# The residual stream kept channel by token through two output projections and a gate, with token factors applied afterwards

**Profile.** One profiled execution on the slowest core, in us unless ns is written; L12 is line 12 of the kernel. 1 busy time (PEld: TensorE's weight loads), 2 busy tenths in 40 slices (PEclk: granted clock), 3 DMA queues, 4 the chain that ended last, 5 costly groups with the idle time before them and its releaser, 6 DMA issues.

```text
span 1293.1 us, 18912 instructions
## 1 busy us (share of the span) xinstructions
PE 1277.0 (99%) x6818; PEld 1096.1 (85%) x6818; DVE 770.7 (60%) x1529; ACT 572.1 (44%) x1144; POOL 515.1 (40%) x709
## 2 busy tenths in 40 slices
PE   9999999999999999999999999999999999999997
PEld 8888889999998888888888888888889998888885
DVE  7444545555555335345478899968887776154234
ACT  8422145454455123124245566586566664033122
POOL 1631044554543744334420433231356654554200
PEclk9999999999999999999999999999999999999999
DMA  6232532121111532224232333242222202422122
GB/s 211 76 114 82 124 113 69 47 74 50 58 33 48 182 101 66 63 81 129 76 90 58 92 97 100 88 131 94 94 82 83 74 18 90 151 90 66 53 65 90
DMA packets 90284, 113.22 MB, mean 88 GB/s; under 512 B 10320, under 2 KB 52560, under 8 KB 90192
## 3 DMA queue, kind: packets, MB, share of 16 engines
q1 hardware_dynamic: 90192, 112.00, 28.3%
HBM read 81.04 MB, written 27.79 MB: 84 GB/s over the span
## 4 chain that ended last, share of the span: by engine, by line
PE 95%; DVE 2%; ACT 2%; issue 1%; POOL 1%; POOLq 0%; ACTq 0%; DVEq 0%
PE psum L1863 27%; PE psum L1865 27%; PE psum L1864 27%; PE psum L2076 5%; PE psum L2060 3%; PE psum L2044 2%; PE psum L1903 2%; PE psum L1914 1%; PE psum L1984 1%; ACT act_hi L1298 0%; PE psum L1884 0%; ACT p L1462 0%; PE psum L1945 0%; POOL small L1268 0%; DVE act_lo L1496 0%
## 5 line engine op out<-in xcount | busy, mean ns | idle before, releaser
L1863 PE MATMUL psum<-ring_hi,act_lo 128*128 128x512 f32 x816 | 321.9, 395 | 0.7 <-DVE act_lo L1851 0.7
L1865 PE MATMUL psum<-ring_hi,act_hi 128*128 128x512 f32 x816 | 318.9, 391 | 0.0
L1864 PE MATMUL psum<-ring_lo,act_hi 128*128 128x512 f32 x816 | 318.7, 391 | 0.0
L1249 POOL CAST ring_hi<-raw 128x512 fp32r<-128x512 f32 x120 | 78.5, 654 | 339.2 <-DMA raw<-in_dsa_w_in 173.8
L1496 DVE TENSOR_TENSOR act_lo<-psum,act_hi 128x512 fp32r<-128x512 f32 (+3 forms) x276 | 155.8, 594 | 63.6 <-ACT act_hi L1298 37.2
L1863 PEld LDWEIGHTS psum<-ring_hi,act_lo 128*128 128x128 f32 x816 | 154.0, 189 | 32.7 <-DVE act_lo L1851 1.4
L1865 PEld LDWEIGHTS psum<-ring_hi,act_hi 128*128 128x128 f32 x816 | 153.8, 188 | 32.2
L1864 PEld LDWEIGHTS psum<-ring_lo,act_hi 128*128 128x128 f32 x816 | 153.9, 189 | 31.0
L1298 ACT ACTIVATE act_hi<-psum 128x512 fp32r<-128x512 f32 (+1 forms) x244 | 114.8, 511 | 143.9 <-PE psum L2076 73.6
L1252 POOL TENSOR_TENSOR ring_lo<-raw,ring_hi 128x512 fp32r<-128x512 f32 x120 | 170.5, 1421 | 9.7
L1268 POOL TENSOR_TENSOR small<-small 128x1 f32<-128x1 f32 x128 | 70.7, 553 | 167.1 <-ACT p L1462 110.3
(11 more groups left out here) (278 smaller groups left out, 2409.8 us busy)
## 6 DMA issues: line engine op xcount, KB each, us to landing
raw<-in_dsa_w_in SPq DMA_DIRECT2D x48, 256.0 KB, 3.1
gz<-z_scratch SPq DMA_DIRECT2D x16, 512.0 KB, 3.4
raw<-in_ple_w_gate SPq DMA_DIRECT2D x32, 256.0 KB, 3.1
raw<-in_mla_w_in SPq DMA_DIRECT2D x19, 256.0 KB, 2.9
xr<-in_x_t SPq DMA_DIRECT2D x16, 256.0 KB, 6.8
z_scratch<-gz SPq DMA_DIRECT2D x16, 256.0 KB, 2.0
raw<-in_mla_w_out SPq DMA_DIRECT2D x16, 256.0 KB, 3.3
p<-in_x SPq DMA_DIRECT2D x16, 256.0 KB, 3.1
```

The lines of the kernel that those rows point to most:

```text
L1249: last = nc.gpsimd.tensor_copy(dst, src[:, c0:c0 + cols])
L1863: nc.tensor.matmul(dst, lhs(1), rhs(0), start=start, stop=False)
L1864: nc.tensor.matmul(dst, lhs(0), rhs(1), start=False, stop=False)
L1865: return nc.tensor.matmul(dst, lhs(0), rhs(0), start=False, stop=stop)
```

**Old kernel.**

- time, median of 3: 1294.73 us
- span of the profiled execution: 1293.1 us
- TensorE matmul busy: 1277.0 us (99%), 6818 instructions
- VectorE busy: 770.7 us (60%)
- ScalarE busy: 572.1 us (44%)
- GpSimd busy: 515.1 us (40%)
- chain that ended last: TensorE 95%, VectorE 2%, ScalarE 2%
- granted TensorE clock, 40 slices: 9 tenths or more in all
- DMA: 88 GB/s mean

**Computes.**

```python
for i in range(DEPTH):                       # 2 layers
    h = rmsnorm(x, norm_in[i])               # over the 1024 channels of a token
    y = mla_branch(h, ...) if i % 2 == 0 else dsa_branch(h, ...)   # ends in (o * silu(z)) @ w_out
    x = x + y
    gate = sigmoid(rmsnorm(x, ple_norm[i]) @ ple_w_gate[i])
    x = x + (p[i] @ ple_w_proj[i]) * gate    # p[i]: 1024 x 256
return rmsnorm(x, final_norm)
```

**Modification.** The residual stream stays channel by token (`xr` as 8 channel blocks x 1024 tokens) through both output projections and layer 0's gate. Their jobs are now 16 (channel block, token half) jobs, with the weights stationary and the activations moving, as many matmuls as before. The norm's gain is a per-partition scale at the split into parts (`x_cut`). The token factor is applied afterwards: layer 0's gate result is multiplied by a row of factors (VectorE) ahead of the sigmoid; in layer 1 the sigmoid takes it as its scale; layer 1's input is multiplied by the row before its split (`x_norm`). Squares are made by ScalarE per unit and added up by GpSimd (`sq_unit`), summed over partitions by 4 matmuls of one column (`sums`), and spread over partitions by a diagonal matrix and two matmuls (`dg`, `rb`). Layer 1's gate and the final norm still work token by channel: `x_turn` turns the stream there, 8 transposes per tile. `norm_a` and `norm_b` are gone. `sums` occurs 6 times, the half-wide `rb` 4 times. At the start of layer 1 the second token half's key job moves behind the second query job.

```diff
+    def next_input(half, units, rb, act_free):
+        x_norm(half, units[:2], rb)
+        for k, d in enumerate(units):
+            x_cut(half, [d], "in1", act_free, ready="xn")
+            x_norm(half, units[k + 2:k + 3], rb)
...
+    def gate0():
...
+            if k in (14, 15):
+                next_input(0, list(range(4 * (k - 14), 4 * (k - 13))), row_at["next0"], end[0])
+            s = proj(0, gj + j, k, ["gr"], {"gr": 1, "sg": 1}, half=half, m=m, slot=k % 2, rb=row_at[half],
+                     wait_add=now["xadd"] - 1, parts=cut_lo[half])
...
+            saved[(half, n)] = add("save_x", {"x2_st": 1}, n=n, half=half, ready=q.after["xadd"]).after["x2_st"]
+            sq_unit(n, half)
...
+            if k == 12:
+                sums(0)
+            if k == 13:
+                row_at["next0"] = row_out(0)
...
-    fk = [key_job(1, 0, 0).after["fk"]]
-    norm_b(last_rows[0], 0, last_rows[1])
+    fk = [key_job(1, 0, 0, parts=cut_lo[0]).after["fk"]]
+    sums(1)
+    cs = add("cs_load", {"cs_ld": 1}, read=now["xsum"])
...
     qi_job(FULL)
     kv_weights(2, 3)
-    fk.append(key_job(1, 0, 1).after["fk"])
+    rb = row_out(1)
+    read_by["G"] = ("rb", now["rb"])
+    next_input(1, list(range(KD)), rb, gate_end[1])
+    qi_job(FULL + 1)
+    kv_weights(4)
+    fk.append(key_job(1, 0, 1, parts=cut_lo[1]).after["fk"])
     rots = [key_back(1, job, fk[job]).after["rot"] for job in range(2)]
     qi_split(FULL)
-    kv_weights(4)
-    qi_job(FULL + 1)
...
+                elif k == "sq_unit" and not n["first"]:          # GpSimd
...
+                    nc.gpsimd.tensor_tensor(sq_acc(half), sq_acc(half), sq_part(n["slot"]), ALU.add).then_inc(sem["xsum"], 1)
...
+                elif k == "x_norm":                              # VectorE
...
+                    nc.vector.tensor_tensor(u, u, row_half(n["half"]), ALU.mult).then_inc(sem["xn"], 1)
+                elif k == "x_cut":
...
+                    nc.vector.scalar_tensor_tensor(act_at(1, n["d"], n["half"] * CW, CW), x_unit(n["d"], n["half"]),
+                                                   gcol[:, c:c + 1], act_at(0, n["d"], n["half"] * CW, CW).bitcast(F32),
+                                                   ALU.mult, ALU.subtract).then_inc(sem["lo"], 1)
...
+                    nc.vector.tensor_tensor(p1[:, n["slot"] * CW:(n["slot"] + 1) * CW], bank(b), row_half(n["half"]),
+                                            ALU.mult).then_inc(sem["gr"], 1)
...
-                elif k == "norm_b":                              # TensorE
-                    pe.wait_ge(sem["xn"], n["xn"])
-                    pe.wait_ge(sem["consts"], 1)
-                    for j in range(2):
-                        bank_free(s, j)
-                        for i in range(4):
-                            c = (4 * j + i) * P
-                            last = nc.tensor.transpose(bank(s.banks[j])[:, i * P:(i + 1) * P],
-                                                       rows[n["slot"]][:, c:c + P], ident[:])
+                elif k == "sums":
...
+                    for i in range(4):
+                        last = nc.tensor.matmul(bank(s.banks[0])[:, i:i + 1], sq_acc(half)[:, i * P:(i + 1) * P], one,
+                                                start=True, stop=True)
...
+                    for part in (1, 0):
+                        last = nc.tensor.matmul(bank(s.banks[0]), ones_r[:], diag[part][:], start=part == 1, stop=part == 0)
...
+                elif k == "x_turn":
...
+                            last = nc.tensor.transpose(bank(s.banks[j])[:, i * P:(i + 1) * P], xr[:, c:c + P], ident[:])
```

More of the change, by code:

```diff
@@ L61 @@
 WARM = 22
-OG_EARLY = {0: {0: [5, 6, 7], 1: [5, 6, 7], 2: [5, 6]}, 1: {t: [3, 4, 5] for t in range(3)}}
+OG_FIRST = {0: [5, 6], 1: [3, 4, 5]}
+OG_SECOND = {0: [7, 0, 1], 1: [0, 1]}
+OG_THIRD = {0: [2, 3, 4], 1: [2, 6, 7]}
+WO_JOBS = [(j, half, m) for j in range(2) for half in (1, 0) for m in range(4)]
+GATE_JOBS = [(j, half, m) for j, half in ((0, 1), (0, 0), (1, 0), (1, 1)) for m in range(4)]
+GATE_TILES = [4, 5, 6, 7, 0, 1, 2, 3]
+GAINS = {"in0": 0, "ple0": 1, "in1": 2, "ple1": 3}
 FIRST_AT = {3: 0, 4: 1, 5: 2, 6: 3, 7: 4}
@@ L185, in plan @@
     lo_at = {}
[L187 to L193, removed]
     def gain(which):
@@ L208, in next_chunk, with og_unit, wo_part @@
         return CHUNKS[at] if at < len(CHUNKS) else None
-    def wo_head(lay, i, t):
-        c = chunk_of(lay, i)
[L213 to L223, removed]
+    og_lo, wo_banks = {}, {}
+    def og_unit(d, half, act_free):
+        s = add("og_split", {"hi": 1, "lo": 1}, d=d, half=half, act_free=act_free)
+        og_lo[(half, d)] = s.after["lo"]
+    def wo_part(lay, i, m, heads):
+        c = chunk_of(lay, i)
+        s = add("wo_part", ring="A", jobs=1, freed=["xadd"], buf=c[6], m=m, heads=heads,
+                parts=[og_lo[(1, d)] for d in heads], w_ready=[w_after[(lay, i, d)] for d in heads])
+        bank_free[s.banks[0]] = [("xadd", now["xadd"] + m + 1)]
+        wo_banks[m] = s.banks[0]
     def proj(lay, i, job, freed, incs, **kw):
         c = chunk_of(lay, i)
-        half = {"z": job // 4, "kpe": job, "kiwi": job}.get(c[2])
+        half = kw.pop("half", {"z": job // 4, "kpe": job, "kiwi": job}.get(c[2]))
+        kw.setdefault("m", job % 4 if c[2] == "z" else 0)
         tiles = [job] if half is None else range(4 * half, 4 * half + 4)
@@ L319, in plan @@
     c_job(4, ring="B", group=None, parts=x_parts[1], tok=second_sums)
-    add("dg", {"dg_hi": 1, "dg_lo": 1})
+    add("dg", {"dg_hi": 1, "dg_lo": 1}, half=None, rs=now["tok_rs"])
     for d in range(4, KD):
@@ L328, in plan @@
         w(next_chunk(0, 1), d, shared=True)
-    add("rb", {"b_full": 2, "rb": 2}, ring="B", jobs=2, freed=["rb"])
+    add("rb", {"b_full": 2, "rb": 2}, ring="B", jobs=2, freed=["rb"], half=None, dg=now["dg_lo"])
     latent_rows = now["xn"]
@@ L501, in plan @@
         else:
-            for t in range(3):
-                og_early(0, t)
+            for d in OG_FIRST[0]:
+                og_unit(d, 1, now["b_full"])
         t_step(0, h, order[6], *pn[6])
@@ L506, in plan @@
             pv_step(0, h, order[4] // 2, lo[5], v_ready, zl)
-            wo_head(0, 4, 0)
+            second_free = now["b_full"]
+            for m in range(2):
+                wo_part(0, 4, m, OG_FIRST[0])
         lo[7] = t_step(0, h, order[7], *pn[7])
@@ L515, in plan @@
         else:
-            wo_head(0, 4, 1)
+            for d in OG_SECOND[0]:
+                og_unit(d, 1, second_free)
+            for m in range(2, 4):
+                wo_part(0, 4, m, OG_FIRST[0])
         pv_step(0, h, order[6] // 2, lo[7], v_ready, zl)
-        if not more:
-            wo_head(0, 4, 2)
         if more and h % 2:
             v_ready = hproj(h + 1, ["v"] * 4)
-    def tail(lay, wo0, last_gain, pa_reader):
-        g1 = gain("ple%d" % lay).after["gain"]
+    sq_n = {"slot": 0}
@@ new lines, in plan, with sq_unit, sums @@
+    add_at, cut_lo, sums_at = {}, {0: [], 1: []}, {}
+    def sq_unit(n, half):
+        first = sq_n.get(half, 0) == 0
+        sq_n[half] = (sq_n.get(half, 0) + 1) % KD
+        slot = sq_n["slot"] % 2
+        if not first:
+            sq_n["slot"] += 1
+        add("sq_unit", {"xsq": 1, "xsum": 0 if first else 1}, n=n, half=half, first=first, slot=slot, ready=add_at[(half, n)])
+    def sums(half):
+        s = add("sums", {"b_full": 1, "tok_ms": 1, "tok_rs": 1}, ring="B", jobs=1, freed=["tok_ms"], half=half, acc=now["xsum"])
+        add("dg", {"dg_hi": 1, "dg_lo": 1}, half=half, rs=s.after["tok_rs"])
+        sums_at[half] = s.after["tok_rs"]
@@ new lines, in row_out, with x_cut @@
+    def row_out(half):
+        s = add("rb", {"b_full": 1, "rb": 1}, ring="B", jobs=1, freed=["rb"], half=half, dg=now["dg_lo"])
+        return s.after["rb"]
+    def x_cut(half, units, gain, act_free, ready="xadd"):
+        for d in units:
+            if d == 0:
+                cut_lo[half] = []
+            s = add("x_cut", {"hi": 1, "lo": 1}, d=d, half=half, gain=GAINS[gain], act_free=act_free, name=ready,
+                    ready=xn_at[(half, d)] if ready == "xn" else add_at[(half, d)])
+            cut_lo[half].append(s.after["lo"])
+            for t in range(4 * half, 4 * half + 4):
+                lo_at[("act", t)] = s.after["lo"]
@@ L526, in tail, with x_norm, wo_stage @@
+    def x_norm(half, units, rb):
+        for d in units:
+            s = add("x_norm", {"xn": 1}, d=d, half=half, rb=rb, saved=saved[(half, d)])
+            xn_at[(half, d)] = s.after["xn"]
+    def next_input(half, units, rb, act_free):
[3 more added lines that the diff above has]
+            x_norm(half, units[k + 2:k + 3], rb)
+    xn_at, saved = {}, {}
+    def wo_stage(lay, wo0, ple):
         rows_free = now["b_full"]
+        for d in OG_THIRD[lay]:
+            og_unit(d, 1, now["b_full"])
+        for d in (4, 5, 6, 7, 0, 1, 2, 3):
+            og_unit(d, 0, now["b_full"])
@@ L527, in tail @@
         ppw = {}
```

(191 more changed lines are left out.)

223 lines of the change are left out of this document (125 added, 98 removed).

**After the run.** Change in run time: +3.3%.

The change makes the kernel slower: 1337.18 us median of 4 runs (1335.53 to 1339.36) against 1294.57 us before (4 runs, 1293.89 to 1295.72), ratio 1.0329, 95% interval 1.0314 to 1.0344. That is 42.6 us. The profiled executions span 1337.5 and 1293.1 us, 44.4 us apart.

The account below looks back on a forecast made before the run. The prediction took TensorE to bound the kernel, busy 1277.0 of 1293.1 us. From 1294.7 us it took off 9.7 us of work and added 10 us of waits: 1295 us, range 1287 to 1300.

Parts of the forecast that it names:

- The starts of the output projections and the gates look covered: Where the output projections and gates start, TensorE was expected not to wait; no time was added for it.
- The waits at the border into layer 1: New TensorE waits where layer 0's gate meets layer 1, about 10 us in sum, taking back the gain.
- the second half's sums: At the border into layer 1, the last unit's squares come late behind VectorE's passes: about 3 us of wait.
- the rotated keys: At layer 1's start, the keys' rotation has lost the query job that hid it: 2 to 3 us of wait.
- The second half's key job: At layer 1's start, 11 us of norms and cuts on VectorE are only partly covered: another 4 to 5 us.
- TensorE's own work: Transposes saved, less turns, factor rows and sums added, in the changed stages: 9.7 us less net.
- The row 0.79 us for eight matmuls: Profile row used to price the 6 added sums of four matmuls at about 0.4 us each.
- The speed of VectorE: Behind layer 0's gate jobs 14 and 15, 8 x_norm passes at 0.69 us and 8 cuts at 0.75: about 11 us.

**Why the prediction was wrong.**

The prediction was 1295 us, no change; measured were 1337.18 us against 1294.57.

**The main cause.** The token factors (the norm's factor of each token, now applied after the products) became a serial chain over four engines (VectorE's drain, ScalarE's square, GpSimd's add, TensorE's sum, GpSimd's power, the diagonal by ScalarE and VectorE, TensorE's row), and TensorE meets it in order, right behind the job that it had just finished. It waited 22.6 us for the sums of squares in five places, after each of which its granted clock was at 1.2 GHz for up to 7 us; the low clock cost another 17.6 us by the windows. Together they are 40 us, against 44.4 us between the two profiles (1.7 us of the clock's part lies behind the keys' waits). With the sums waiting for their own token half alone the kernel took 1317.7 us, and with them one job earlier in the engines' lists 1314.2 us: 23 us of the 42.6 us come from where the chain stands. In the last projection and gate, where nothing else waits for it, the sums of their own half took back 8.4 of the 13.7 us added.

**"The starts of the output projections and the gates look covered": wrong, and the step that failed.** I had checked that each factor would be ready by the job that uses it, not what the sums themselves wait for. The plan names the count of all squares so far, so the sums of one half waited for the job of the other half that TensorE had just left, and in three of the four places VectorE had four cuts (the passes that make the low parts of the other half's activations) ahead of that job's drain. Four waits of 5.0, 5.1, 4.1 and 5.0 us, 19.2 us, had no term in the sum. Here is the first of them in the timeline after the change; TensorE's job 13 ends at 489.3 us:

```profile
486.40 1.30 POOL L1417 TENSOR_TENSOR p<-p,cs 128x512 f32<-128x512 f32 x1 [2.55 <-ACT cs L1459]
486.97 4.62 DVE L1725 SCALAR_TENSOR_TENSOR act_lo<-xr,gcol,act_hi 128x512 fp32r<-128x512 f32 x4 [1.31 <-ACT act_hi L1465]
...
491.51 0.68 DVE L1834 TENSOR_TENSOR xr<-psum,p 128x512 f32<-128x512 f32 x1
492.22 0.63 ACT L1459 ACTIVATE cs<-xr 128x512 f32<-128x512 f32 x1 [3.44 <-DVE xr L1834]
...
492.93 1.26 POOL L1417 TENSOR_TENSOR p<-p,cs 128x512 f32<-128x512 f32 x1 [2.55 <-ACT cs L1459]
494.24 1.87 PE L2069 MATMUL psum<-small,p 128*128 128x1 f32 x8 [5.00 <-POOL p L1417]
```

Cuts, drain, square, add, sum: each starts when the one above it ends.

**The waits at the border into layer 1, about 10 us: right in the sum, in part by luck.** Measured were 3.4 us for the second half's sums (3 foretold) and 2.3 us for the rotated keys (2 to 3 foretold). The second half's key job waited only 1.8 us for its cuts (4 to 5 foretold), and the first half's key job, for which nothing was foretold, 2.0 us: 9.5 us in all. Not foretold either were 5.0 us of low clock behind them. With the sums one job earlier, leaving the second half's factor out took the kernel from 1314.2 to 1306.1 us.

**The low clock behind a wait: missing.** The kernel before had a mean granted clock of 0.998 and showed no such loss, so the prediction priced a wait at its own length. After the change the mean was 0.983. With matmuls that nobody reads put into five waits the kernel took 1330.1 us, 7.1 us less, while the sums came no sooner. With the sums' waits for their own half alone, runs of one and the same kernel spanned 1312.7 us at a mean clock of 0.996 and 1320.1 us at 0.989.

**TensorE's own work, 9.7 us less: right in kind, too large.** The row 0.79 us for eight matmuls is one token sum (four matmuls of one column appear as eight), so six sums cost 4.7 us and not 2.4. With 20.9 us of norm transposes gone, 7.0 us of turns and 1.8 us of factor rows added, the saving is 7.4 us; where a sum follows a wait it took 1.6 to 1.9 us, at the low clock.

**The speed of VectorE: too high where GpSimd works.** The prediction took 0.75 us for a cut. Alone they took that, but four took 4.62 us beside GpSimd. With the adds of the squares moved from GpSimd to VectorE the kernel took 1328.5 us and the waits for the sums fell from 22.6 to 14.7 us.

The sum of what was measured: -7.4 (work) + 22.6 (sums) + 6.1 (cuts and keys at the border) + 1.1 (three waits for the 256-wide split of p in layer 1) + 17.6 (clock) + 0.6 (from VectorE's last pass to the end, 3.66 for 3.03 us) = 40.6 of 44.4 us. The other 3.8 us weren't isolated; every matmul behind a wait shows 0.50 us for 0.39, over some twenty waits, which is about half of them.

**Not settled.** No run took all of the waits away. That the new layout would beat the kernel before if they were gone is only argued, from the 7.4 us. In the last projection and gate it isn't borne out: with the sums waiting for their own half alone, no wait for sums and no low clock are left there, and the stage still takes 235.4 us for 230.1. As many transposes as before stand there, and two sums more (1.6 us).

**What to carry to other kernels.**

When an engine is busy for 99% of the time, work saved on it is worth its length, but a wait put on it can cost more than its length, as its clock falls with it: here 22.6 us of waits for the sums were followed by low clock that cost 15.9 us. Shortening such a wait need not help the clock: with the squares added by VectorE, a wait of 2.2 us was followed by 7 us at a clock of 0.51, where one of 5.0 us had been followed by 7 us at 0.52. Before a reduction is moved to other engines, write down for each of them what stands ahead of it in its in-order list, and make the semaphore count that it waits for the last one that it needs, not the latest that has been issued. Here a saving of 7 us could not carry a chain of six hops. Sums placed one job earlier hid two of three factor rows but for 1.3 and 0.2 us; the third waited 4.1 us, as GpSimd's two small instructions stood behind a weight split. So such a chain has to be placed early in the list of every engine that it crosses.

**What the runs showed of the hardware.**

Beside the clock: VectorE instructions with two SBUF inputs and GpSimd's instructions held each other up. Over the kernel after the change, the cuts (L1725) and the multiplies by the row (L1721) took, as minimum, median and maximum in ns:

```profile
L1725 DVE SCALAR_TENSOR_TENSOR act_lo<-xr,gcol,act_hi x48: 734/761/1781, 480.4 to 1224.7; 128x512 fp32r<-128x512 f32 x48
```

```profile
L1721 DVE TENSOR_TENSOR xr<-xr,gz x16: 675/680/1773, 625.1 to 669.9; 128x512 f32<-128x512 f32 x16
```

A pair of them in the timeline at the border, the cut waiting out the GpSimd pass that had begun before it:

```profile
661.49 1.62 POOL L1394 TENSOR_TENSOR ring_lo<-raw,ring_hi 128x512 fp32r<-128x512 f32 x1
661.88 1.78 DVE L1725 SCALAR_TENSOR_TENSOR act_lo<-xr,gcol,act_hi 128x512 fp32r<-128x512 f32 x1
```

The GpSimd pass ends at 663.11 us and the cut 0.55 us later, though it takes 0.74 us alone: for most of the overlap it made no headway. The Trainium skill, "GPSIMD Engine Reference", section 1 (Specifications), lists the SBUF interfaces as shared with VectorE, with contention for instructions with two SBUF inputs; the trace agrees. GpSimd pays too: a cast that takes 0.61 us alone took 1.08 us beside the cuts.
